# Last three slabs of each output stage run tile by tile; the normalisation of token tile 0 is moved ahead of the last half of tile 1

## The chip, the cores and the metric

The kernel runs as one program on one core of one Trainium2 chip. The metric is the device time of that program in microseconds (us). The core has five engines that the text names: TensorE (PE in the profile, PEld for its weight loads), VectorE (DVE), ScalarE (ACT), GpSimd (POOL) and SyncE (SP, which only issues DMAs). They run side by side and wait for each other through semaphores: an instruction raises a semaphore when it ends, and an instruction of another engine waits for the count.

## The reference

Six stages are applied one after the other to a sequence of 256 tokens of 1024 numbers in float32. Each stage ends with a sum into the residual stream and a normalisation, and its result is what the next stage starts from:

```
h = LN(a*h + mixer_ab(h))       stage "ab"      pooling and retention
h = LN(a*h + peer(h))           stage "peer0"   a = 4 ** 0.25
h = LN(a*h + mixer_c(h))        stage "c"       gated linear attention
h = LN(a*h + peer(h))           stage "peer1"
h = concat(16 meta tokens, h);  n = RMS(h)
h = h + mixer_s(n);  n = RMS(h) stage "s"       state space and short convolution
h = h + peer(n);  out = RMS(h)  stage "peer2"

LN(x)  = (x - mean(x)) * rsqrt(mean((x - mean(x))**2) + 1e-5) * g + b
RMS(x) = x * rsqrt(mean(x*x) + 1e-6) * g
```

`peer` scores 128 x 128 experts per token and keeps 16 for each of 8 heads; the kernel computes it densely, over all 128 blocks of 128 experts. Every stage closes with a product `y @ W_out` over 8 (ab, c), 16 (s) or 128 (peer) blocks of 128 rows of weights.

## The kernel before

**Slabs.** All weights are streamed from DRAM as slabs of 128 x 1024 float32 (512 KB). A slab passes through a ring of three slots (`SLOTS`). SyncE loads it into `ring` (`put`, in `sync_program`; it waits until the slot's previous slab has had its `w_lo` made). ScalarE rounds it into `w_hi` (`split_lead`, L807; it waits until TensorE has used the slab three before). GpSimd or VectorE makes the remainder `w_lo = ring - w_hi` (`split_rest`, L524): GpSimd in the mixer stages, in the query stage of a peer and in the first 67 of its 128 `u` slabs, VectorE in the rest of a peer. TensorE then computes each float32 product as three passes, hi*hi, hi*lo and lo*hi (`split_matmuls`, L573).

**Output stages.** In the closing product of a stage (`row_slab`, `rows`) a slab is one block of rows of `W_out`. Its other operand is `c_hi`, `c_lo`, the 128 x 256 coefficients of the slab, also split in two, by VectorE (`coef`, L1217, in the mixers; `coef_rest`, L1226, in a peer, where ScalarE writes `c_hi`). The result stands in four PSUM banks `acc[0..3]`: token tile 0 (tokens 0 to 127) in two halves of 512 columns, then token tile 1 in two halves. A slab is 12 matmuls: 2 tiles x 2 halves x 3 passes. A counter `used` rises when a slab's last matmul is done.

**The tail** (`row_tail`, L748). The last slabs of every output stage, numbered here end-3, end-2 and end-1, go in this order: all of end-3; tile 0 of end-2; tile 0 of end-1 (now tile 0 is complete: semaphore `tile_full`); tile 1, first half, of end-2 and end-1 (`tile_full` again); tile 1, second half, of end-2 and end-1 (`used`). Tile 0 is so complete 12 matmuls before the end.

**The normalisation.** VectorE (`layer_norm`, L1104) adds the residual to one half of one tile at a time (`residual(t, half)`, L1090), with a row sum; `minus_mean(t)` (L1114) makes the mean of a tile; ScalarE squares the centred halves with a row sum (`centred_squares`, L859, instructions at L874); VectorE's `centre` (L1122) then replaces the half in PSUM by (x - mean) * gain, `variance` (L1126) makes the variance, ScalarE takes the root (`std`, L857), VectorE inverts it (L1101) and `scale(t, half)` (L1131) writes the half of the new h. VectorE's order is written out by hand at L1134 to L1162. In it both tiles are centred before the first is scaled.

After stages s and peer2 (`RMS_AFTER`) the shorter `finish_rms` (L1164) takes the place of this: residual, squares by ScalarE (`tile_squares`, L878), `mean_square` (L1182, L1186), and `rms_norm` (L1197), which multiplies h by the inverse root and the gain into the work buffer, with both tensors read from SBUF. After peer1 both come: the layer norm, then the RMS norm that opens stage s; 16 meta tokens are normed on the way (`norm_meta`, L1207).

**Into the next stage.** ScalarE's order at a stage's end is written out in `finish` (L886): the squares and roots, mixed with `split_lead` of the next stage's first three slabs, here end, end+1 and end+2, and with `lead_x`, which rounds the transposed h into `x_hi` (L850). TensorE transposes the normed h (`transpose_x`, L650: four 128 x 128 blocks for each half of a tile, in the order in which the halves come), VectorE makes `x_lo` (`rest_x`, L1074), and the first slab of the next stage (`features`, L576 to L578 with `col` as the output) can start when the halves 0 of both tiles are there.

Of the kernel before, what the change touches and what calls it, by code (L numbers as in the profile page):

```python
# [31 lines left out]
NT = T // P  # L32
META = 16
TM = T + META
SLOTS = 3
# [110 lines left out]
class Kernel:  # L146


    def __init__(self, nc, ctx, dram, out, stages):
# [23 lines left out]
        def sem(name):  # L173
            self.sem_names.append(name)
            return ctx.enter_context(nc.semaphore(name))
# [40 lines left out]
        self.act_step = sem("act_step")  # L216
        self.h_part = sem("h_part_ready")
        self.tile_full = sem("tile_summed_in_psum")
        self.half_done = sem("half_of_slab_done")
        self.mean = sem("mean_ready")  # L220
        self.xt = sem("x_transposed")
        self.xhi = sem("x_hi_ready")
# [111 lines left out]
def view(t, at, *shape, p=P):  # L334

    n = int(np.prod(shape))
    v = t[0:p, at:at + n]
    if len(shape) == 1:
        return v
    names = "abcd"[:len(shape)]  # L340
    sizes = dict(zip(names[1:], shape[1:], strict=True))
    return v.rearrange(f"p ({' '.join(names)}) -> p {' '.join(names)}", **sizes)
# [226 lines left out]
class Tensor:  # L569
# [178 lines left out]
    def row_tail(self, end):  # L748

        k, pe = self.k, self.pe  # L750
        last = end - 1
        self.row_slab(Slab(end - SLOTS))

        def part(n, t, half):
            slot = n % SLOTS
            cut, cols = slice(t * P, (t + 1) * P), slice(half * 512, (half + 1) * 512)
            return self.split_matmuls(k.acc[t * 2 + half][:, :], (k.c_hi[slot][:, cut], k.c_lo[slot][:, cut]),
                                      (k.w_hi[slot][:, cols], k.w_lo[slot][:, cols]), False, n == last,
                                      skip_group_check=True)

        for n in (last - 1, last):
            pe.wait_ge(k.coef[n % SLOTS], k.rows_in_slot(Slab(n), 1))
            self.slab_ready(Slab(n))
            for half in range(2):
                ins = part(n, 0, half)
        ins.then_inc(k.tile_full, 1)
        for half in range(2):
            part(last - 1, 1, half).then_inc(*((k.used, 1) if half else (k.half_done, 1)))
            part(last, 1, half).then_inc(*((k.used, 1) if half else (k.tile_full, 1)))

    def row_stage(self, name, count, at=0, to=None):
        for n in range(at, count - SLOTS if to is None else to):
# [27 lines left out]
class Scalar:  # L800
# [85 lines left out]
    def finish(self, name, end):  # L886

        k, act = self.k, self.act
        after = k.stages[k.stages.index(name) + 1:][:1]
        act.activation(k.small[:, 46:47], k.small[:, 47:48], ACT.Sqrt)  # L890
        if after == ("s",):
            self.w.next(k.meta, 16)
            self.square(MixS(k).meta, 2 * NT)
            self.tile_std(NT)
        self.split_lead(Slab(end))
        if name in RMS_AFTER:
            for t in range(NT):
                self.tile_squares(t)
            if after:
                self.lead_x([0])  # L900
                self.split_lead(Slab(end + 1))
                self.lead_x([1])
                self.split_lead(Slab(end + 2))
            return
        eps = k.small[:, 49:50]
        if after != ("s",):
            for t in range(NT):
                self.centred_squares(t)
            for t in range(NT):
                self.tile_std(t, eps)  # L910
            self.split_lead(Slab(end + 1))
            self.lead_x([0])
            self.lead_x([1])
            self.split_lead(Slab(end + 2))
        else:
            for t in range(NT):
                self.centred_squares(t)
                if t:
                    self.tile_std(0, eps)
                self.split_lead(Slab(end + 1 + t))  # L920
            self.tile_std(1, eps)
            self.lead_meta()
            for t in range(NT):
                self.tile_squares(t)
            self.lead_x(range(NT), at=META)

    def peer(self, layer):
# [125 lines left out]
class Vector:  # L1053
# [50 lines left out]
    def layer_norm(self, slot, last, rms_next):  # L1104
        k, dve, own = self.k, self.dve, self.own
        gain, bias = view(k.big, G_AT[slot], D), view(k.big, G_AT[slot] + D, D)
        means = self.w.count(k.mean)

        def residual(t, half):
            self.add_residual(t, half, last, DN_ALPHA, sums=True)  # L1110

        def minus_mean(t):
            own.join()
            dve.tensor_scalar(k.small[:, 20 + t:21 + t], k.small[:, 16 + 2 * t:17 + 2 * t],  # L1114
                              k.small[:, 17 + 2 * t:18 + 2 * t], -1.0 / D, ALU.add, ALU.mult).then_inc(k.mean, 1)
            self.w.skip(k.mean, 1)

        def centre(t, half):
            self.w.next(k.sq)
            dve.wait_ge(k.mean, means + t + 1)  # L1120
            acc = k.acc[t * 2 + half][:, :]
            own.do(dve.scalar_tensor_tensor(acc, acc, k.small[:, 20 + t:21 + t], gain[:, half * 512:(half + 1) * 512],  # L1122
                                            ALU.add, ALU.mult))

        def variance(t):
            dve.tensor_scalar(k.small[:, 4 + t:5 + t], k.small[:, 40 + 2 * t:41 + 2 * t],  # L1126
                              k.small[:, 41 + 2 * t:42 + 2 * t], 1.0 / D, ALU.add, ALU.mult).then_inc(k.var, 1)

        def scale(t, half):
            cut, acc = slice(half * 512, (half + 1) * 512), k.acc[t * 2 + half][:, :]  # L1130
            dve.scalar_tensor_tensor(k.h[:, t, cut], acc, k.small[:, 12 + t:13 + t], bias[:, cut], ALU.mult, ALU.add)\  # L1131
               .then_inc(k.rms_in if rms_next else k.h_part, 1)

        residual(0, 0)  # L1134
        residual(0, 1)
        minus_mean(0)
        residual(1, 0)
        self.w.next(k.param[slot], 32)
        centre(0, 0)
        residual(1, 1)  # L1140
        minus_mean(1)
        centre(0, 1)
        variance(0)
        centre(1, 0)
        centre(1, 1)
        variance(1)
        own.join()
        self.inverse_std(0)
        scale(0, 0)
        scale(0, 1)  # L1150
        self.inverse_std(1)
        scale(1, 0)
        if rms_next:
            self.mean_square(0)
            scale(1, 1)
            self.rms_norm(0, 2)
            self.mean_square(1)
            self.rest_meta()
            self.rms_norm(1, 2)
        else:  # L1160
            scale(1, 1)
            self.w.skip(k.h_part, 4)  # L1162
# [520 lines left out]
class MixC:  # L1683
# [215 lines left out]
    def vector(self, e):  # L1899
# [69 lines left out]
        for group, (t, half) in enumerate(self.GROUPS):  # L1969
            w.next(m["c_state_psum"])  # L1970
            step = self.states_before(group)
            for n, bank in zip(self.chunks(t), self.outer_banks(t), strict=True):
# [9 lines left out]
                ins.then_inc(m["c_state"], 1)  # L1982
                step += 1
        finish(0)
        finish(1)
        first = k.first["c_out"]
        dve.wait_ge(k.evac, k.cols_before[first])
# [750 lines left out]
```

## Time and profile before

| what | value |
| --- | --- |
| median of 3 runs | 2937.74 us (2934.17 to 2943.93) |
| the profiled execution | 2932.24 us, of which 2930.4 us is the span from the first to the last instruction |
| busy share of the span | PE 98%, PEld 89%, DVE 67%, ACT 53%, POOL 31% |
| granted TensorE clock, mean | 0.993 |
| DMA | 515 MB, 176 GB/s, engines busy 55% of the span |
| the chain that ended last | PE 89%, DVE 4%, POOL 2%, ACT 2%, issue 2% |

TensorE is busy nearly all the time, and the chain of work that ended last lies on it for 89% of the span. What does not lie on it is short stretches. Five of them are the joints between the stages, where the normalisation stands between the last matmul of one stage and the first of the next; a sixth is the end. A granted clock of 1.00 means 2.4 GHz, 0.50 means 1.2 GHz.

### The profile page before, as it was taken

The numbers are of one execution on the slowest core, as the hardware profiler recorded it, in microseconds if no ns is written. First come the engines' busy times: TensorE is split into PE (matmuls) and PEld (weight loads), VectorE is DVE, ScalarE is ACT, GpSimd is POOL, SyncE is SP. The second block draws the span as 40 slices with busy tenths as digits, with TensorE's granted clock in tenths as the row PEclk, the third lists the DMA queues.
The fourth block names the chain that finished last, engine by engine and source line by source line (L and its number), as shares of the span: only waits on it lengthen the run. The fifth ranks groups of instructions, "written<-read, shape, count | busy, mean of one in ns | idle before, by whom it ended". The sixth has DMA issues, their size and how long they took to land.

```text
span 2930.4 us, 59400 instructions
## 1 busy us (share of the span) xinstructions
PE 2859.1 (98%) x21369; PEld 2615.1 (89%) x21369; DVE 1957.5 (67%) x3366; ACT 1559.2 (53%) x2555; POOL 923.0 (31%) x369
## 2 busy tenths in 40 slices
PE   8899999999998989999999999899999999999999
PEld 7899999888888879999998888789799999988887
DVE  4388577787555645957778855675629757788655
ACT  4444544676555544454467755554644544577554
POOL 3689600000004757980000000255779820000000
PEclk9999999999999999999999999999999999999999
DMA  6566655555754446665555575433465655555654
GB/s 217 157 183 185 185 168 170 173 177 175 239 193 151 144 126 184 180 186 172 171 173 172 179 233 195 151 124 128 155 191 179 187 174 171 173 172 178 206 193 162
DMA packets 146463, 515.19 MB, mean 176 GB/s; under 512 B 17552, under 2 KB 18576, under 8 KB 146336
## 3 DMA queue, kind: packets, MB, share of 16 engines
q1 hardware_dynamic: 146336, 513.46, 54.8%
q8 instruction: 84, 1.38, 0.2%
q14 instruction: 43, 0.35, 0.0%
HBM read 509.20 MB, written 4.19 MB: 175 GB/s over the span
## 4 chain that ended last, share of the span: by engine, by line
PE 89%; DVE 4%; POOL 2%; ACT 2%; issue 2%; DMA 0%; SPq 0%; DVEq 0%; ACTq 0%; POOLq 0%
PE col L576 15%; PE col L578 15%; PE col L577 15%; PE acc L576 13%; PE acc L578 12%; PE acc L577 12%; POOL w_lo L527 2%; PE col L709 2%; PE acc L709 2%; PE acc L669 1%; DVE work L1929 1%; ACT w_hi L815 1%; DVE work L2386 0%; ACT work L874 0%; PE acc L2197 0%
## 5 line engine op out<-in xcount | busy, mean ns | idle before, releaser
L527 POOL TENSOR_TENSOR w_lo<-ring,w_hi 128x1024 fp32r<-128x1024 f32 x365 | 922.8, 2539 | 1440.6 <-ACT w_hi L815 1439.7
L815 ACT ACTIVATE w_hi<-ring 128x1024 fp32r<-128x1024 f32 x941 | 993.3, 1056 | 534.3 <-PE acc L578 449.4
L576 PE MATMUL col<-x_hi,w_hi 128*128 128x256 f32 (+1 forms) x3976 | 1128.1, 284 | 11.9 <-DVE x_lo L1074 6.0
L577 PE MATMUL col<-x_lo,w_hi 128*128 128x256 f32 (+1 forms) x3976 | 1121.9, 282 | 0.0
L578 PE MATMUL col<-x_hi,w_lo 128*128 128x256 f32 (+1 forms) x3976 | 1121.2, 282 | 0.0
L527 DVE TENSOR_TENSOR w_lo<-ring,w_hi 128x1024 fp32r<-128x1024 f32 x576 | 704.4, 1223 | 370.8 <-ACT w_hi L815 367.4
L576 PEld LDWEIGHTS col<-x_hi,w_hi 128*128 128x128 f32 x3976 | 753.0, 189 | 16.7 <-issue 10.2
L578 PEld LDWEIGHTS col<-x_hi,w_lo 128*128 128x128 f32 x3976 | 754.2, 190 | 0.0
L577 PEld LDWEIGHTS col<-x_lo,w_hi 128*128 128x128 f32 x3976 | 750.0, 189 | 0.7
L576 PE MATMUL acc<-w_hi,c_hi 128*128 128x512 f32 x1664 | 655.0, 394 | 4.7 <-POOL w_lo L527 2.1
L578 PE MATMUL acc<-w_hi,c_lo 128*128 128x512 f32 x1664 | 649.2, 390 | 0.0
L577 PE MATMUL acc<-w_lo,c_hi 128*128 128x512 f32 x1664 | 648.3, 390 | 0.0
L822 ACT ACTIVATE work<-col 128x256 f32 (+1 forms) x464 | 178.3, 384 | 733.9 <-PE col L578 733.9
L576 PEld LDWEIGHTS acc<-w_hi,c_hi 128*128 128x128 f32 x1664 | 312.9, 188 | 69.4 <-issue 4.0
L578 PEld LDWEIGHTS acc<-w_hi,c_lo 128*128 128x128 f32 x1664 | 312.6, 188 | 66.0
L577 PEld LDWEIGHTS acc<-w_lo,c_hi 128*128 128x128 f32 x1664 | 313.0, 188 | 63.1
L1230 DVE TENSOR_TENSOR c_lo<-work,c_hi 128x256 fp32r<-128x256 f32 x390 | 165.4, 425 | 14.3 <-ACT c_hi L979 14.0
L979 ACT ACTIVATE c_hi<-work 128x256 fp32r (+1 forms) x384 | 153.8, 401 | 0.0
L1237 DVE MAX8 work<-work 128x8 f32<-128x128 f32 (+1 forms) x144 | 35.4, 321 | 166.1 <-ACT work L936 165.8
L1363 DVE SCALAR_TENSOR_TENSOR work<-acc,work 128x512 f32 (+1 forms) x96 | 61.9, 686 | 97.1 <-PE acc L709 97.1
L1352 DVE TENSOR_TENSOR h_tok<-mask_i,pairs_of_gate 128x2048 f16<-128x2048 f16 x96 | 123.6, 1287 | 0.0
L984 ACT ACTIVATE h_tok<-iota_fp,neg_i 128x128 f16<-128x128 f16 x384 | 121.9, 388 | 0.2
(294 smaller groups left out, 1876.3 us busy)
## 6 DMA issues: line engine op xcount, KB each, us to landing
ring<-in_u SPq DMA_DIRECT2D x384, 512.0 KB, 3.6
ring<-in_v SPq DMA_DIRECT2D x384, 512.0 KB, 3.5
ring<-in_wq SPq DMA_DIRECT2D x48, 512.0 KB, 3.6
ring<-in_s_in SPq DMA_DIRECT2D x21, 512.0 KB, 3.2
ring<-in_c_in SPq DMA_DIRECT2D x16, 512.0 KB, 3.7
ring<-in_s_out SPq DMA_DIRECT2D x16, 512.0 KB, 3.2
ring<-in_s_gate SPq DMA_DIRECT2D x12, 512.0 KB, 3.2
ring<-in_s_conv SPq DMA_DIRECT2D x12, 512.0 KB, 3.2
```

Of the source, the lines that this page charges most:

```text
L527: eng.tensor_tensor(k.w_lo[s.slot][:, :], k.ring[s.slot][:, :], k.w_hi[s.slot][:, :].bitcast(F32), ALU.subtract).then_inc(k.lo[s.slot], 1)
L576: pe.matmul(out, a[0], b[0], start=start, stop=False, **kw)
L577: pe.matmul(out, a[0], b[1], start=False, stop=False, **kw)
L578: return pe.matmul(out, a[1], b[0], start=False, stop=stop, **kw)
L709: ins = pe.matmul(banks[t // HALF][:, t % HALF * EARLY:(t % HALF + 1) * EARLY], k.oh1[:, t, :], k.oh2[:, n, t, :], start=n == 0, stop=n == ...
L815: act.activation(k.w_hi[s.slot][:, :], k.ring[s.slot][:, :], ACT.Copy).then_inc(k.hi[s.slot], 1)
L822: act.activation(dst, src, func).then_inc(k.evac, 1)
L979: act.activation(k.c_hi[s.slot][:, :], act_of[:, s.index(values), :], ACT.Copy).then_inc(k.coef_h, 1)
L984: act.activation(k.oh1[:, t, :], k.iota_b[:, :], ACT.Abs, bias=k.neg_i1[:, at])\
L1230: dve.tensor_tensor(k.c_lo[s.slot][:, :], src, k.c_hi[s.slot][:, :].bitcast(F32), ALU.subtract).then_inc(k.coef[s.slot], 1)
L1352: dve.tensor_tensor(k.oh2.rearrange("p n t (i two) -> p n t i two", two=2), mask.unsqueeze(1).to_broadcast(shape), k.gate[:, bass.ds(b.ind ...
L1363: ins = dve.scalar_tensor_tensor(part, banks[half][:, :].rearrange("p (t i) -> p i t", t=HALF), 1.0 / GATE_UNIT, part, ALU.mult, ALU.mult)
```

## The change

In the tail all three last slabs now run tile 0 first, and then tile 1 half by half, all three slabs in each half. Tile 0 is complete 18 matmuls before the end. TensorE needs tile 0 of end-1 right after 12 matmuls of the tail, where before it came after 18. The slab end-3 is now released only three matmuls into the last half. The semaphore `half_done` goes.

VectorE now finishes tile 0 (centre, variance, centre, inverse root, scale) ahead of centring tile 1; only the residual and the mean of tile 1's last half stand between. ScalarE takes the root of tile 0 right after its squares, and `split_lead(end)` follows this root, where it came first of all before. Before stage s, `split_lead(end+1)` now comes after the root of tile 1 and ahead of the RMS squares, and `split_lead(end+2)` after the RMS squares. After the stages s and peer2, `split_lead(end)` comes between the squares of tile 0 and those of tile 1.

```diff
     def row_tail(self, end):
+        slabs = range(end - SLOTS, end)
         last = end - 1
-        self.row_slab(Slab(end - SLOTS))
...
-        for n in (last - 1, last):
+        for n in slabs:
             pe.wait_ge(k.coef[n % SLOTS], k.rows_in_slot(Slab(n), 1))
             self.slab_ready(Slab(n))
             for half in range(2):
                 ins = part(n, 0, half)
         ins.then_inc(k.tile_full, 1)
         for half in range(2):
-            part(last - 1, 1, half).then_inc(*((k.used, 1) if half else (k.half_done, 1)))
-            part(last, 1, half).then_inc(*((k.used, 1) if half else (k.tile_full, 1)))
+            for n in slabs:
+                ins = part(n, 1, half)
+                if half:
+                    ins.then_inc(k.used, 1)
+            if not half:
+                ins.then_inc(k.tile_full, 1)
...
     def finish(self, name, end):
-        self.split_lead(Slab(end))
         if name in RMS_AFTER:
-            for t in range(NT):
-                self.tile_squares(t)
+            self.tile_squares(0)
+            self.split_lead(Slab(end))
+            self.tile_squares(1)
...
-        eps = k.small[:, 49:50]
+        for t in range(NT):
+            self.centred_squares(t)
+            self.tile_std(t, k.small[:, 49:50])
+            if t == 0:
+                self.split_lead(Slab(end))
+        self.split_lead(Slab(end + 1))
         if after != ("s",):
-            for t in range(NT):
-                self.centred_squares(t)
-            for t in range(NT):
-                self.tile_std(t, eps)
-            self.split_lead(Slab(end + 1))
             self.lead_x([0])
             self.lead_x([1])
             self.split_lead(Slab(end + 2))
         else:
-            for t in range(NT):
-                self.centred_squares(t)
-                if t:
-                    self.tile_std(0, eps)
-                self.split_lead(Slab(end + 1 + t))
-            self.tile_std(1, eps)
             self.lead_meta()
             for t in range(NT):
                 self.tile_squares(t)
+            self.split_lead(Slab(end + 2))
             self.lead_x(range(NT), at=META)
...
     def layer_norm(self, slot, last, rms_next):
         def centre(t, half):
-            self.w.next(k.sq)
-            dve.wait_ge(k.mean, means + t + 1)
+            if half == 0:
+                self.w.next(k.sq)
+                dve.wait_ge(k.mean, means + t + 1)
...
         def variance(t):
+            self.w.next(k.sq)
...
         centre(0, 0)
+        variance(0)
+        centre(0, 1)
         residual(1, 1)
         minus_mean(1)
-        centre(0, 1)
-        variance(0)
-        centre(1, 0)
-        centre(1, 1)
-        variance(1)
-        own.join()
         self.inverse_std(0)
         scale(0, 0)
         scale(0, 1)
+        centre(1, 0)
+        variance(1)
+        centre(1, 1)
         self.inverse_std(1)
         scale(1, 0)
```

## Rows read from the trace of the kernel before

**Rows 1.** Busy time by stretch, five joints: stretch, length, PE, PEld, DVE, ACT, POOL, clock, DMA.

```profile
93.70:103.00 9.30, 3.44 (x17) 3.23 (x17) 8.30 (x18) 6.21 (x14) 2.38 (x1) 0.82 0.20 54
902.80:912.10 9.30, 3.30 (x16) 3.09 (x17) 8.30 (x18) 6.22 (x14) 2.37 (x1) 0.82 0.18 53
1065.10:1074.30 9.20, 3.67 (x16) 3.27 (x16) 8.20 (x18) 5.86 (x14) 2.36 (x1) 0.63 0.22 63
1874.10:1887.60 13.50, 4.47 (x24) 3.64 (x24) 12.21 (x29) 10.43 (x27) 4.71 (x2) 0.62 0.35 117
2118.00:2123.90 5.90, 2.63 (x16) 1.69 (x17) 5.33 (x12) 4.90 (x12) 1.25 (x1) 1.00 0.23 70
```

**Rows 2.** Timeline, tail of ab: start, us, engine, line, operation [idle before, releaser].

```profile
86.53 2.39 POOL L527 TENSOR_TENSOR w_lo<-ring,w_hi 128x1024 fp32r<-128x1024 f32 x1 [0.79 <-ACT w_hi L815]
86.58 2.62 DVE L1223 TENSOR_TENSOR c_lo<-work,c_hi 128x256 fp32r<-128x256 f32 x1
...
89.27 0.49 PE L576 MATMUL acc<-w_hi,c_hi 128*128 128x512 f32 x1
...
94.18 0.68 DVE L1090 SCALAR_TENSOR_TENSOR acc<-h_tok,acc 128x512 f32<-128x512 f32 x1
```

**Rows 3.** Timeline, tail of peer0 and joint to stage c.

```profile
894.39 0.39 PE L576 MATMUL acc<-w_hi,c_hi 128*128 128x512 f32 x1
...
896.83 0.42 DVE L1230 TENSOR_TENSOR c_lo<-work,c_hi 128x256 fp32r<-128x256 f32 x1
...
902.33 0.39 PE L578 MATMUL acc<-w_hi,c_lo 128*128 128x512 f32 x1
...
903.34 0.68 DVE L1090 SCALAR_TENSOR_TENSOR acc<-h_tok,acc 128x512 f32<-128x512 f32 x1
...
904.24 0.75 DVE L1122 SCALAR_TENSOR_TENSOR acc<-acc,small,work 128x512 f32<-128x512 f32 x1
...
905.17 1.57 DVE L1122 SCALAR_TENSOR_TENSOR acc<-acc,small,work 128x512 f32<-128x512 f32 x2
...
907.78 3.30 PE L650 MATMUL acc<-ident,h_tok 128*128 128x128 f32 x16 [5.07 <-DVE h_tok L1131]
...
908.49 1.41 DVE L1131 SCALAR_TENSOR_TENSOR h_tok<-acc,small,work 128x512 f32<-128x512 f32 x2
...
912.11 0.36 PE L576 MATMUL col<-x_hi,w_hi 128*128 128x256 f32 x1 [1.02 <-DVE x_lo L1074]
```

**Rows 4.** Timeline, tail of stage c.

```profile
1058.07 2.39 POOL L527 TENSOR_TENSOR w_lo<-ring,w_hi 128x1024 fp32r<-128x1024 f32 x1 [0.33 <-ACT w_hi L815]
...
1065.60 0.68 DVE L1090 SCALAR_TENSOR_TENSOR acc<-h_tok,acc 128x512 f32<-128x512 f32 x1
```

**Rows 5.** Timeline, end of peer1 and joint to stage s.

```profile
1870.55 1.27 DVE L1207 SCALAR_TENSOR_TENSOR work<-work,small 16x1024 f32<-16x1024 f32 x1
...
1874.96 0.68 DVE L1090 SCALAR_TENSOR_TENSOR acc<-h_tok,acc 128x512 f32<-128x512 f32 x1
...
1877.66 1.04 ACT L815 ACTIVATE w_hi<-ring 128x1024 fp32r<-128x1024 f32 x1
...
1879.39 0.63 ACT L874 ACTIVATE work<-h_tok 128x512 f32<-128x512 f32 x1 [0.33 <-DVE h_tok L1131]
...
1880.96 0.20 DVE L1182 TENSOR_TENSOR small<-small 128x1 f32<-128x1 f32 x1
...
1882.11 1.41 DVE L1197 SCALAR_TENSOR_TENSOR work<-h_tok,small,work 128x512 f32<-128x512 f32 x2
```

**Rows 6.** Timeline, tail of stage s and joint to peer2.

```profile
2110.82 2.67 DVE L1223 TENSOR_TENSOR c_lo<-work,c_hi 128x256 fp32r<-128x256 f32 x1
...
2117.95 0.69 DVE L1090 SCALAR_TENSOR_TENSOR h_tok<-h_tok,acc 128x512 f32<-128x512 f32 x1
...
2118.75 1.41 DVE L1197 SCALAR_TENSOR_TENSOR work<-h_tok,small,work 128x512 f32<-128x512 f32 x2
```

**Rows 7.** Busy time by stretch (columns as in Rows 1), early in stage c.

```profile
924.21:927.62 3.41, 3.41 (x18) 3.41 (x17) 0.00 (x0) 0.14 (x1) 3.30 (x2) 0.50 0.70 204
```

More of the change, by code:

```diff
@@ L218, in __init__ @@
         self.tile_full = sem("tile_summed_in_psum")
-        self.half_done = sem("half_of_slab_done")
         self.mean = sem("mean_ready")
```

## The prediction

> **What bounds the kernel now.** I read the page's first lines, then the chain of waits, then the busy time by stretch, then the timelines of the joints. The page says that TensorE is busy 98% of the span and carries 89% of the chain that ended last. So a change to the normalisation can only act where TensorE stands idle, and the reader is to look at how much there is of that. The stretches between the last matmul of a stage and the first of the next are 9.30, 9.30, 9.20, 13.50 and 5.90 us long [rows 1], 47.2 us in all. In them VectorE is busy 8.30 of 9.30 us: it is VectorE's chain of small steps that ends last there, with ScalarE's squares between. The end of peer2 is a sixth such stretch. That is 1.8% of the time at stake, of which an edit to the order moves a part.
>
> I call the joints A (ab to peer0), B (peer0 to c), C (c to peer1), D (peer1 to s), E (s to peer2), and the end F.
>
> **The tail: what TensorE gets.** In B the tail's 36 matmuls run without a gap from 894.39 to 902.33 [rows 3], 0.2268 us from one to the next. Tile 0 is now complete 18 instead of 12 matmuls before the end, 6 x 0.2268 = 1.36 us earlier, if TensorE is not held up. But tile 0 of the last slab now stands after 12 matmuls, 2.72 us, instead of after 18, 4.08 us. So the slab's `w_lo` and `c_lo` must be ready 1.36 us sooner, and nothing in the change makes them so: `split_lead(end-1)` still waits until slab end-4 has been used. Stage by stage:
>
> - B: `c_lo` of the last slab ends at 896.83 + 0.42 = 897.25 [rows 3]; TensorE can go on about 0.06 later and would want it at 894.39 + 2.72 = 897.11. It stands for 0.2 us. D and F run the same loop: 0.2 us each.
> - A: `c_lo` runs 86.58 to 89.20, TensorE takes it up at 89.27 [rows 2], already its 19th matmul of the tail, so the first was at about 85.2 and the 13th would be at 87.9. It stands for 1.36 us: tile 0 is complete no sooner, and TensorE ends 1.36 us later.
> - C: here `w_lo` is last, 1058.07 + 2.39 = 1060.46 [rows 4]. TensorE's last matmul ends at about 1065.05 [rows 1], so the 36 began at 1056.7, and the 13th would be at 1059.44. It stands for 1.1 us and ends that much later; tile 0 gains 0.3.
> - E: `c_lo` ends at 2110.82 + 2.67 = 2113.49 [rows 6], as in A: 1.36 us later.
>
> **The layer norms: what VectorE gets (A, B, C).** In the old order the residual of tile 1's last half (B: 903.34) is followed by a mean, centre and variance of tile 0, centres and variance of tile 1, and four scales, which end at 908.49 + 1.41 = 909.90 [rows 3]. In the new one the centre and the variance of tile 0 stand before that residual. They take 0.93 us, from the start of one centre (904.24) to that of the next (905.17) [rows 3]. About 0.09 comes back, because the reciprocal of tile 1 now follows a centre and not a scale: 0.84 us off this part. Behind it, TensorE had all 16 transposes to do in one run of 3.30 us (0.21 each [rows 3]), and the first matmul came 912.11 - 909.90 = 2.21 us after the last scale. Now 8 of them are done early. From the scale before last, which ends 0.67 us before the last, come 4 transposes (about 0.8 to 1.15 us), a rounding of 0.6 and an `x_lo` of 0.7 and a hand-over: 1.6 to 1.95 us after the last scale, 0.26 to 0.6 saved; I take 0.43. So a joint gains 0.84 + 0.43 = 1.27 us, less what the residual of the last half starts later:
>
> - B: TensorE ends at 902.33 + 0.39 + 0.2 = 902.92; VectorE comes from `centre(0,1)` at 903.17 by the spacings above, where it was 903.34. Gain 1.27 + 0.17, 1.4 us (1.2 to 1.6).
> - A: it was 94.18 [rows 2]. TensorE now ends at 95.0, and since tile 0 comes no sooner, variance and centre of tile 0 (0.93) end at about 95.26: 1.08 later. Gain 0.2 us (0 to 0.4).
> - C: it was 1065.60 [rows 4]; now TensorE ends at 1066.15 and VectorE is free at 1066.38: 0.78 later. Gain 0.5 us (0.3 to 0.7).
>
> The squares of tile 0 and `split_lead(end)` now lie on ScalarE beside TensorE's last matmuls and cost nothing; `split_lead(end)` (1.04 us [rows 5]) waits for the late release of slab end-3, 1.36 us before TensorE's end, and is over before the mean of tile 1 comes. GpSimd's `w_lo` of slab end is ready some 5 us before the first matmul of the next stage, and the reload of its ring slot starts about 4 to 7 us later than before; the covers are the joint itself and that slab end+3 is split only after the next stage's first column. One increment less on TensorE costs nothing.
>
> **D, before stage s.** VectorE is in `norm_meta` until 1870.55 + 1.27 = 1871.82 [rows 5]; tile 0's residual started when that ended, so an earlier tile 0 is no use. The residual of the last half goes from 1874.96 [rows 5] to 1876.04, for variance and centre now stand ahead of it. Its mean comes at 1877.03, ScalarE's two squares (0.81 each with the accumulator read) end at 1878.66, the variance at 1879.35. In the old program ScalarE began the RMS squares of tile 0 at 1879.39 [rows 5]. In the new order the root of tile 1 (1879.37) and `split_lead(end+1)`, 0.95 us of issue, stand before them: they start at 1880.72 and end at 1882.26. There `mean_square`, L1182, which ran at 1880.96 [rows 5], can come at 1882.29. But GpSimd's `w_lo` of end+1 now runs from about 1880.68 to 1883.05.
>
> Does GpSimd hold VectorE up? In rows of before it does: the subtraction that makes `c_lo` takes 0.42 us in peer0 [rows 3] and 2.62 and 2.67 us in A and E [rows 2, 6], where it begins 0.05 us after GpSimd's 2.39 us and ends 0.28 us after it. In all of them VectorE reads two tensors from SBUF. L1182 does so too, and L1197 as well; that L1197 meets GpSimd, no row shows. I take it that both wait. The Trainium skill says so (SBUF — State Buffer, "Who interferes with whom": a VectorE instruction with two SBUF inputs shuts out, or is shut out by, a GpSimd instruction that reads SBUF, whoever is first, for its whole length); by this rule the change loses in D and E, and the `c_lo` rows agree with it.
>
> So L1182 ends at about 1883.1 instead of 1881.16 and `rms_norm`, 1882.11 [rows 5], comes 2.0 us later, with all behind it. D loses 2.0 us, 1.2 without the lock. `split_lead(end+2)` now comes after tile 1's root, and its GpSimd part at about 1887.1, 0.2 us after the last L1197 has begun; were GpSimd first, that would be another 2.4 us.
>
> **E, before peer2.** The residual of the last half follows TensorE's end: 2117.95 [rows 6] becomes 2119.31, so the first L1197 is ready at 2120.10 instead of 2118.75 [rows 6]. ScalarE's `split_lead(end)` now follows the root of tile 0 (2118.3) and GpSimd works from 2119.54 to 2121.93. L1197 then ends about 2122.5 instead of 2120.8: 1.7 us more. E loses 3.05 us, 1.35 without the lock, up to 4.8 if the clock is low behind the longer wait.
>
> **F** ends after TensorE's end, 0.2 us later.
>
> **The sum.** -0.2 (A) - 1.4 (B) - 0.5 (C) + 2.0 (D) + 3.05 (E) + 0.2 (F) = +3.15 us on the profiled execution of 2932.24 us. That one lies below the median of the runs, 2937.74; the sum moves both alike: 2935.4 profiled, 2940.9 as a median. With both ends of each term: -0.4 - 1.6 - 0.7 + 1.2 + 1.35 + 0 = -0.15, and 0 - 1.2 - 0.3 + 4.4 + 4.8 + 0.2 = +7.9.
>
> **Rivals.**
>
> *No lock on L1182 and L1197.* D +1.2, E +1.35, sum +0.65: 2938.4. For it: VectorE's instructions with one operand in PSUM overlap with GpSimd here without loss. Against it: the `c_lo` rows. Chance 0.2.
>
> *The tail is not held up.* If the last slab's parts come 1.36 us sooner than the rows say, A and C gain as B does, 1.4 us each, and E loses only the lock at most: -4.2 + 2.0 + 0 to 1.7, about -1.5: 2936.2. The rows of A, C and E speak against it. Chance 0.1.
>
> *Slower: the clock stays low into the next stage.* TensorE's granted clock in the joints was 0.82, 0.82, 0.63 and 0.62 [rows 1], so it falls in them, and it was back at 1.00 when the next stage began. The joints now have another pattern, two bursts of transposes with pauses. If the low stretch ends after the first matmul, each costs half its length at most: one early in stage c is 3.41 us long with TensorE busy throughout [rows 7], 1.7 us. At all five joints 8.5 us, with the 3.15 together +11.7: 2949.4. It decides from the point where the low stretch outlasts the pause. Against it: joint E, where pauses are short, had 1.00. Chance 0.08.
>
> *Faster.* To win over 8.8 us, the five joints would have to shrink by a fifth. No row offers it; chance 0.04, for what I have not seen. The forecast itself keeps 0.58.
>
> **How the numbers follow.** A measurement of this kernel can tell about 0.3%, 8.8 us, from no change. Forecast, no lock and no hold-up lie within it: 0.88; slower takes 0.08, faster 0.04. The likeliest case's own range is 2937.6 to 2945.6. The three runs lie 3.6 us below to 6.2 above their median; with the hold-up rival and that scatter the range is 2932 to 2949.
>
> **What would show it.** In the changed profile: in A and E the 13th matmul of the tail waits 1.4 us for `c_lo`, in C 1.1 us for `w_lo`, in B, D and F 0.2; the joint B is 1.2 to 1.6 us shorter from TensorE's end on; `mean_square` in D and the first L1197 in E end right after GpSimd's `w_lo`, L1197 taking some 2.4 us. I am wrong if tile 0 in A or E is complete over 1 us before its old place, if L1197 takes 0.75 us beside a running GpSimd, or if the next stages differ in length.

## The result: 0.15% slower

The changed kernel takes 2941.49 us (median of 22 runs, 2936.57 to 2944.08); the kernel before takes 2935.89 (median of 22 runs, 2931.57 to 2943.93; the first three of them gave the 2937.74 from which the forecast started). The ratio is 1.0015, with a 95% interval from 1.0009 to 1.0021. That is 4.4 us, from 2.6 to 6.2; it is not the quotient of the two medians, which lie 5.6 us apart. Forecast were 3.15 us, with a range of 2932 to 2949 for the time. So the change costs time, but the totals alone do not tell the forecast 3.15 us from what was measured. The traces do tell what was missing in it.

The two profiled executions lie further apart, 2932.24 and 2943.36 us with spans of 2930.4 and 2941.6, because the one of before is among its fastest. For the account I cut each trace at the joints: a joint runs from the end of the last matmul of a stage's tail to the start of the first matmul of the next stage, a stage is what lies between two joints (ab counts from its first matmul on). Lengths in us:

| | ab | A | peer0 | B | c | C | peer1 | D | s | E | peer2 | F |
| --- | --- | --- | --- | --- | --- | --- | --- | --- | --- | --- | --- | --- |
| before | 80.7 | 9.33 | 799.8 | 9.39 | 152.9 | 9.32 | 799.7 | 13.58 | 230.2 | 6.01 | 799.7 | 6.84 |
| changed | 85.4 | 7.53 | 802.2 | 7.60 | 151.9 | 7.47 | 802.0 | 14.94 | 232.7 | 8.06 | 802.2 | 6.84 |

The joints together are 2.0 us shorter and the stages 13.3 us longer, 11.2 in sum, the difference of the two spans to 0.1 us. Of the 13.3, 3.4 are in the middle of ab, where the clock was low for 6.8 us at 62 us, ahead of every changed instruction, in this execution and not in that of before. The rest lies where the change acts, and this is how the trace shows it.

**The tails.** Timeline of the changed kernel, the last slabs of ab, c and s (start, us, engine, line, operation, idle time before it and its releaser):

```profile
89.80 2.59 DVE L1222 TENSOR_TENSOR c_lo<-work,c_hi 128x256 fp32r<-128x256 f32 x1
...
92.44 0.50 PE L575 MATMUL acc<-w_hi,c_hi 128*128 128x512 f32 x1 [1.14 <-DVE c_lo L1222]
...
1059.20 2.37 POOL L526 TENSOR_TENSOR w_lo<-ring,w_hi 128x1024 fp32r<-128x1024 f32 x1 [0.33 <-ACT w_hi L818]
...
1061.72 0.47 PE L575 MATMUL acc<-w_hi,c_hi 128*128 128x512 f32 x1 [0.97 <-POOL w_lo L526]
...
2118.80 0.47 PE L575 MATMUL acc<-w_hi,c_hi 128*128 128x512 f32 x1 [1.22 <-POOL w_lo L526]
```

TensorE stands idle for 1.14, 0.97 and 1.22 us in the middle of the tail, behind the last slab's remainder. With the 0.39 us of the matmul before it and less the usual 0.227 from matmul to matmul, the tails are 1.30, 1.13 and 1.38 us longer; 1.36, 1.1 and 1.36 were forecast. In A the row answers to the `c_lo` of [rows 2].

**The joints.** The changed kernel, the five joints A to E (stretch, length, PE, PEld, DVE, ACT, POOL, granted clock, DMA share, GB/s), which answer to [rows 1]:

```profile
98.22:105.75 7.53, 3.29 (x17) 2.44 (x17) 6.84 (x16) 5.74 (x12) 4.71 (x2) 0.82 0.28 95
907.96:915.57 7.61, 3.29 (x18) 2.44 (x17) 6.92 (x16) 5.82 (x12) 4.71 (x2) 0.77 0.21 70
1067.44:1074.91 7.47, 3.22 (x17) 2.36 (x17) 6.85 (x16) 5.74 (x12) 4.72 (x2) 0.84 0.29 90
1876.90:1891.84 14.94, 4.53 (x25) 3.67 (x25) 12.67 (x29) 10.98 (x26) 7.33 (x3) 0.65 0.21 71
2124.50:2132.57 8.07, 3.95 (x18) 3.18 (x17) 6.93 (x12) 5.07 (x12) 3.63 (x2) 0.67 0.35 95
```

And the timeline of joint B, which answers to [rows 3]:

```profile
903.99 0.70 DVE L1088 SCALAR_TENSOR_TENSOR acc<-h_tok,acc 128x512 f32<-128x512 f32 x1 [1.82 <-PE acc L577]
...
908.09 0.69 DVE L1088 SCALAR_TENSOR_TENSOR acc<-h_tok,acc 128x512 f32<-128x512 f32 x1
...
910.00 1.32 PE L649 MATMUL acc<-ident,h_tok 128*128 128x128 f32 x8 [2.03 <-DVE h_tok L1131]
...
912.14 1.41 DVE L1131 SCALAR_TENSOR_TENSOR h_tok<-acc,small,work 128x512 f32<-128x512 f32 x2
912.95 1.97 PE L649 MATMUL acc<-ident,h_tok 128*128 128x128 f32 x8 [1.63 <-DVE h_tok L1131]
...
915.57 0.55 PE L575 MATMUL col<-x_hi,w_hi 128*128 128x256 f32 x1 [0.65 <-DVE x_lo L1072]
```

TensorE's tail ended at 907.96. The residual of the last half comes 0.13 us later, where before it came 0.63 after the end, and the last scale ends 5.59 us after the end (912.14 + 1.41 = 913.55), where before it was 7.19. The transposes come in two bursts of eight, each after a pause, and the second burst takes 1.97 us, the first 1.32.

**What the forecast had priced at nothing.** The first 5 us of the next stage behind each joint, the changed kernel and then the kernel before (same columns; a row of the same five joints each):

```profile
105.75:110.75 5.00, 5.00 (x26) 5.00 (x27) 1.05 (x2) 0.93 (x2) 2.37 (x1) 0.58 0.52 141
915.57:920.57 5.00, 5.00 (x30) 5.00 (x31) 3.77 (x9) 3.69 (x4) 2.37 (x1) 0.67 0.42 117
1074.91:1079.91 5.00, 5.00 (x26) 5.00 (x27) 1.05 (x2) 0.93 (x1) 2.37 (x1) 0.56 0.58 154
1891.84:1896.84 5.00, 5.00 (x28) 5.00 (x29) 1.69 (x6) 0.21 (x1) 0.20 (x1) 0.68 0.36 108
2132.57:2137.57 5.00, 5.00 (x24) 5.00 (x25) 1.04 (x2) 0.78 (x1) 3.41 (x2) 0.51 0.44 120
```

```profile
102.96:107.96 5.00, 5.00 (x42) 5.00 (x43) 1.05 (x2) 1.98 (x3) 2.87 (x2) 1.00 0.47 158
912.11:917.11 5.00, 5.00 (x42) 5.00 (x43) 4.62 (x4) 1.84 (x2) 2.40 (x1) 1.00 0.41 120
1074.37:1079.37 5.00, 5.00 (x42) 5.00 (x43) 1.05 (x2) 2.26 (x3) 2.85 (x2) 1.00 0.51 139
1887.68:1892.68 5.00, 5.00 (x40) 5.00 (x41) 1.93 (x6) 1.06 (x1) 0.52 (x1) 1.00 0.02 3
2123.93:2128.93 5.00, 5.00 (x43) 5.00 (x43) 1.05 (x2) 1.99 (x3) 3.97 (x3) 1.00 0.58 158
```

The reader is to see the clock, 0.51 to 0.68 against 1.00, and the matmuls begun, 24 to 30 against 40 to 43. The low clock is paid behind the joint, in a stretch where TensorE has no pause that would hide it. In A, B and C the joint is shorter than before; in D and E it is longer, and the low stretch that begins in it is longer too (13.7 us in place of 10.2 in D; 10.2 in place of none in E). In E TensorE's longest pause was 1.64 us before, and is 3.15 us now, since it waits for the locked L1196 shown below. The kernel before:

```profile
2119.55 1.32 PE L650 MATMUL acc<-ident,work 128*128 128x128 f32 x8 [1.64 <-DVE work L1197]
```

The peers are 2.3 to 2.5 us longer; 0.3 of that is the hold-up in their tails.

**The lock.** Timeline of joints D and E of the changed kernel, which answer to [rows 5, 6]:

```profile
1882.95 2.35 POOL L526 TENSOR_TENSOR w_lo<-ring,w_hi 128x1024 fp32r<-128x1024 f32 x1 [1.51 <-ACT w_hi L818]
...
1884.50 0.82 DVE L1181 TENSOR_TENSOR small<-small 128x1 f32<-128x1 f32 x1 [1.38 <-ACT work L877]
...
2124.71 2.35 POOL L526 TENSOR_TENSOR w_lo<-ring,w_hi 128x1024 fp32r<-128x1024 f32 x1 [6.05 <-ACT w_hi L818]
...
2125.34 2.93 DVE L1196 SCALAR_TENSOR_TENSOR work<-h_tok,small,work 128x512 f32<-128x512 f32 x2
...
2127.66 1.97 PE L649 MATMUL acc<-ident,work 128*128 128x128 f32 x8 [3.15 <-DVE work L1196]
```

L1181, an addition of one column, takes 0.82 us in place of 0.15 to 0.20 and ends with GpSimd (1885.30, its end at 1885.32). The two L1196 take 2.93 us in place of 1.41 and the first of them, 2.27 us long, ends behind GpSimd (2127.06).

### The profile page after: what moved, and what is told of

The parts are those of the page before. It is cut to its first block, busy times and chain, and to the rows that moved or that the text cites. A ratio compares the mean times of both kernels' runs of the same rounds, so it can differ in the third digit from the quotient of the medians.

```text
span 2941.6 us, 59388 instructions
## 1 busy us (share of the span) xinstructions
PE 2872.2 (98%) x21369; PEld 2622.5 (89%) x21369; DVE 1952.4 (66%) x3366; ACT 1560.1 (53%) x2555; POOL 923.8 (31%) x369
## 3 DMA queue, kind: packets, MB, share of 16 engines
q8 instruction: 84, 1.38, 0.2%
## 4 chain that ended last, share of the span: by engine, by line
PE 88%; DVE 5%; POOL 3%; ACT 2%; issue 2%; DMA 0%; SPq 0%; DVEq 0%; ACTq 0%; POOLq 0%
PE col L575 15%; PE col L577 15%; PE col L576 15%; PE acc L575 12%; PE acc L577 12%; PE acc L576 12%; POOL w_lo L526 3%; PE col L708 2%; PE acc L708 2%; PE acc L668 1%; DVE work L1928 1%; ACT w_hi L818 1%; PE acc L2196 0%; DVE work L2385 0%; DVE acc L1121 0%
## 5 line engine op out<-in xcount | busy, mean ns | idle before, releaser
L575 PEld LDWEIGHTS col<-x_hi,w_hi 128*128 128x128 f32 x3976 | 755.8, 190 | 13.7 <-issue 7.7
L1229 DVE TENSOR_TENSOR c_lo<-work,c_hi 128x256 fp32r<-128x256 f32 x390 | 165.2, 424 | 13.7 <-ACT c_hi L977 13.4
```

The lines of the kernel that those rows point to most:

```text
L575: pe.matmul(out, a[0], b[0], start=start, stop=False, **kw)
L1229: dve.tensor_tensor(k.c_lo[s.slot][:, :], src, k.c_hi[s.slot][:, :].bitcast(F32), ALU.subtract).then_inc(k.coef[s.slot], 1)
```

## The experiments

The theory was: the change costs by TensorE's hold-ups in three tails, by the lock in D and E, and by a low clock carried into the next stage, and it wins in the layer norm's order. The rivals were that one of these is harmless, and that the low clock behind the joints is chance. Times are medians of 5 to 12 runs where no other number is given; the ratio is to 21 or 23 runs of the kernel before on the same chip, and, as above, it is not the quotient of the medians.

**Order alone.** The changed kernel with the tail of before.

```diff
-        for n in slabs:
+        self.row_slab(Slab(end - SLOTS))
+        for n in (last - 1, last):
             pe.wait_ge(k.coef[n % SLOTS], k.rows_in_slot(Slab(n), 1))
             ...
```

> The tail of before with VectorE's and ScalarE's new orders. Theory (the change costs through TensorE being held up in the tail, through the GpSimd lock before peer2 and through a low clock carried into the next stage): the hold-ups go, so TensorE passes the 13th and 19th matmul of the tails of ab, c and s as before (no wait over 0.4 us); but tile 0 is complete only 12 matmuls before the end, so the residual of tile 1's last half starts about 1.7 us after TensorE's end and not 0.1, and the joints A, B, C are about 8.6 to 9.0 us (changed kernel 7.5, before 9.3). Before peer2 the first L1197 begins before GpSimd, and the second is locked. Time within 0 to +5 us of before. Rival (the tail is harmless and the new orders themselves cost): the time is that of the changed kernel, +5.6 us, or more.

Measured: 2943.39 us, ratio 1.0019 (1.0010 to 1.0028). No wait stands in the tails of ab, c and s, and joints A, B, C are 8.87, 8.97 and 8.89 us. So the mechanism is as expected, and the price isn't: +7.0 us in the medians, over the +5 of the theory and on the rival's side. The trace offers two reasons. In the first 5 us behind the joints the clock was 0.59, 0.50, 0.71, 1.00 and 0.70 in this profile, so the low clock does not need the new tail. And taking the hold-up away wins nothing in A and C: there a joint is 1.4 us longer for a tail 1.3 or 1.1 us shorter. Over all six, the joints are 4.9 us longer than the changed kernel's and the tails 4.7 us shorter: beside the new orders, the new tail costs nothing in sum, as the rival says. In E, GpSimd came between the two last steps of tile 0 (L1193 here), and the second waited:

```profile
2127.39 3.51 DVE L1193 SCALAR_TENSOR_TENSOR work<-h_tok,small,work 128x512 f32<-128x512 f32 x2
...
2127.78 2.58 POOL L527 TENSOR_TENSOR w_lo<-ring,w_hi 128x1024 fp32r<-128x1024 f32 x1 [5.69 <-ACT w_hi L815]
```

**Tail alone.** The kernel before with the new tail.

```diff
-        self.row_slab(Slab(end - SLOTS))
-        for n in (last - 1, last):
+        for n in slabs:
             pe.wait_ge(k.coef[n % SLOTS], k.rows_in_slot(Slab(n), 1))
             ...
```

> The new tail with the old orders of VectorE and ScalarE. split_lead(end), still first on ScalarE, now waits for the late release of slab end-3, and tile 0's squares queue behind it. Theory: hold-ups of 1.36, 0.2, 1.1, 0.2, 1.36, 0.2 us in the six tails (4.4 us), tile 0's squares in B begin about 0.8 us later than before, before peer2 about 3 us later; time 7 to 12 us above before. Rival (the new tail is harmless): within 3 us of before.

Measured: 2950.98 us, ratio 1.0047 (1.0034 to 1.0061), +14.6 us in the medians: the theory's side, and more than its 7 to 12. ScalarE before peer2 (start, us, line, wait):

```profile
2130.06 1.06 ACT L818 ACTIVATE w_hi<-ring 128x1024 fp32r<-128x1024 f32 x1 [7.16 <-PE acc L577]
2131.03 0.61 ACT L877 ACTIVATE work<-h_tok 128x512 f32<-128x512 f32 x1
```

The split of the next stage's first slab waits 7.16 us for TensorE, and tile 0's squares queue behind it until 2131.03, 0.35 us before the tail's end (2131.38). Joint E is 8.78 us long; A, B and C are 9.95. The hold-ups are 1.3, 0.3, 1.1, 0.3, 1.4 and 0.3 us, close to the expected. The new tail without the new orders is the worst of all: they belong together. The surplus over 12 us fits the low clock, 0.53 to 0.59 behind four of the five joints, but no run takes it away here.

**TensorE kept busy.** The changed kernel with added matmuls in the joints.

```diff
-BUSY = {"ab": (0, 0, 12), "peer0": (0, 0, 0), "c": (0, 0, 0), "peer1": (0, 0, 0), "s": (0, 0, 0), "peer2": (0, 0, 0)}
+BUSY = {"ab": (0, 0, 12), "peer0": (16, 12, 5), "c": (16, 12, 5), "peer1": (16, 12, 5), "s": (72, 0, 5), "peer2": (24, 0, 6)}
```

> The changed kernel with added matmuls on TensorE (a bf16 product into a free PSUM bank, nothing read from it) in the five joints: 16, 12 and 5 before, between and after the transposes in A, B, C, 72 and 5 in D, 24 and 6 in E. Theory (the clock falls in the joints and stays low into the next stage, 3 to 5 us at half speed each): the granted clock in and right behind the joints is 1.00, the first column of the next stage comes about 2 us sooner after its first matmul (5.0 us in the changed kernel's profile, 2.9 before) at the four or five joints, time 6 to 10 us below the changed kernel, so at or below before. Rival (the low clock behind the joints in that one profile is chance and costs the median nothing): time as the changed kernel's, +5.6 us, or above it by what the added matmuls delay.

Measured: 2936.58 us, ratio 1.0002 (0.9993 to 1.0011): 4.9 us below the changed kernel's median (by the two ratios 0.13%, 3.8 us), short of the 6 to 10 expected, and level with the kernel before. Three of the joints, and the stages' first 5 us behind them (columns as above):

```profile
95.20:102.30 7.10, 6.27 (x50) 4.66 (x48) 6.87 (x16) 5.95 (x12) 4.72 (x2) 1.00 0.27 84
1872.40:1886.90 14.50, 11.72 (x101) 9.59 (x101) 12.61 (x29) 10.84 (x26) 6.93 (x3) 1.00 0.23 74
2119.60:2127.10 7.50, 5.88 (x46) 4.34 (x45) 6.92 (x12) 4.90 (x12) 3.62 (x2) 1.00 0.29 84
```

```profile
102.26:107.26 5.00, 5.00 (x42) 5.00 (x43) 1.04 (x2) 2.06 (x3) 2.88 (x2) 1.00 0.53 170
1886.93:1891.93 5.00, 5.00 (x40) 5.00 (x41) 1.94 (x6) 1.06 (x1) 1.13 (x2) 1.00 0.31 105
2127.11:2132.11 5.00, 5.00 (x42) 5.00 (x43) 1.05 (x2) 2.00 (x3) 3.97 (x3) 1.00 0.58 150
```

The clock is 1.00 in all five joints and behind them, the peers are 800.1, 800.0 and 800.0 us long again, and the joints A to C shrink by another 0.4 to 0.5 us since the second burst of transposes runs at full clock (1.32 us in A in place of 1.97). The first column of the next stage comes 1.5 to 2.2 us sooner after its first matmul at A, C, D and E (3.12 us in place of 5.00 at A), as expected, but at B it comes later, 7.15 us in place of 5.03: there a lock returned that had gone in the changed kernel (see the last section). Stage c is 155.8 us long in place of 151.9, with 17.0 us of low clock in it in place of 10.1; whether the latter is chance, no run here shows. So the low clock, in the joints and behind them, costs the changed kernel some 4 to 5 us in the totals.

**One SBUF input.** The changed kernel, the RMS norm's last step with a PSUM bank in the gain's place.

```diff
-                                     k.small[:, 12 + t:13 + t], view(k.big, G_AT[slot], D)[:, cut],
+                                     k.small[:, 12 + t:13 + t], k.acc[t * 2 + half][:, :],
```

> The changed kernel, but the RMS norm's last step (L1196 there) multiplies by the tile's own PSUM bank and not by the gain in SBUF, so it leaves out the gain: one SBUF input in place of two. Theory (the lock needs two SBUF inputs): before peer2 the first L1196 takes 0.75 us although GpSimd makes w_lo beside it (2.2 us in the changed kernel), and the joint E is 1.5 us shorter (8.06 to about 6.5 us). Rival (VectorE is held up by GpSimd whatever its second operand): it ends after GpSimd as in the changed kernel, E unchanged.

Measured: 2938.28 us, a single run; the kernel leaves out the gain. Timeline of joint E:

```profile
2122.00 2.36 POOL L526 TENSOR_TENSOR w_lo<-ring,w_hi 128x1024 fp32r<-128x1024 f32 x1 [6.07 <-ACT w_hi L818]
...
2122.63 1.40 DVE L1196 SCALAR_TENSOR_TENSOR work<-h_tok,small,acc 128x512 f32<-128x512 f32 x2
2123.95 0.43 DVE L1181 TENSOR_TENSOR small<-small 128x1 f32<-128x1 f32 x1
```

Both L1196 run in 1.40 us in the middle of GpSimd's work, and joint E is 6.28 us long in place of 8.06, a little more than the 1.5 expected. TensorE's longest pause in it is again 1.64 us and the clock in the joint 1.00, which is part of the gain: kept busy, with the lock in place, E was 7.5 us long. L1181, still with two SBUF inputs, waits again and ends with GpSimd (2124.36). So it is the second SBUF input that decides for L1196.

**The kernel before, kept busy.** Only `BUSY` is changed.

```diff
+BUSY = {"ab": (0, 0, 12), "peer0": (40, 0, 4), "c": (40, 0, 4), "peer1": (40, 0, 4), "s": (68, 0, 4), "peer2": (12, 6, 4)}
```

> The kernel before with added matmuls in its joints (40 and 4 in A, B, C, 68 and 4 in D, 12, 6 and 4 in E), nothing else. Theory (in the kernel before the low clock lay inside the joints, in the transposes, and was over when the next stage began, so it cost little): the clock in the joints is 1.00, the 16 transposes take about 2.2 us in place of 3.3, the joints A, B, C shrink by 0.3 to 1.2 us, the stages keep their lengths (peers 799.7 to 800.1), time 1 to 4 us below before. Rival (added matmuls win whatever the kernel, so the changed kernel's recovery says nothing of the change): time 5 us or more below before.

Measured: 2934.80 us, ratio 0.9987 (0.9978 to 0.9995): 2.05 us below by the medians, as the theory said (by the ratio 3.8 us, 1.5 to 6.5, which does not quite shut out the rival's 5). Joints A to C are 8.68, 8.75 and 8.67 us (0.65 less each), D 13.30, E 6.02, and the peers stay at 799.7 to 799.9. The clock was 1.00 in four joints; in D it was 0.93, and 0.85 in the 5 us behind it. So in this kernel the low clock costs about 2 us, inside the joints. The changed kernel kept busy stands at +0.2 to its own runs of before, this one at -2.05: with TensorE kept busy on both sides the change costs about 2.2 us by the medians. The ratios, 1.0002 and 0.9987, say 4.4 us, as much as without added matmuls; the totals do not settle it. The traces of this pair give +2.7 us for joints and tails together.

**Is it chance where the clock is low?** Both kernels unchanged, one more profile each.

> The kernel before, unchanged, a second profile. Theory (the low clock of the joints lies inside them in this kernel and seldom reaches the next stage): in at least 4 of the 5 joints the first 5 us of the next stage have a granted clock of 0.95 or more, the three peers are 799.7 us long each. Rival (whether it reaches over is chance in either kernel): 2 joints or more with less, and one peer or more of 801.5 us or more.

> The changed kernel, unchanged, a second profile. Theory (the low clock reaches over the joint's end in this kernel as a rule): in at least 4 of the 5 joints the first 5 us of the next stage have a granted clock under 0.8, the three peers are 801.5 to 802.5 us long each. Rival (chance): 2 joints or more at 0.95 or more, one peer or more of 800.2 us or less.

The kernel before again (2936.93 us), then the changed kernel again (2939.96 us), the first 5 us behind the joints A to E:

```profile
106.26:111.26 5.00, 5.00 (x27) 5.00 (x28) 1.05 (x2) 1.05 (x2) 2.38 (x1) 0.61 0.45 142
917.14:922.14 5.00, 5.00 (x42) 5.00 (x43) 4.63 (x4) 1.91 (x2) 2.40 (x1) 1.00 0.41 121
1079.50:1084.50 5.00, 5.00 (x42) 5.00 (x43) 1.05 (x2) 2.26 (x3) 2.85 (x2) 0.99 0.43 134
```

```profile
1891.09:1896.09 5.00, 5.00 (x28) 5.00 (x29) 1.72 (x6) 0.24 (x1) 0.20 (x1) 0.68 0.32 108
2131.26:2136.26 5.00, 5.00 (x42) 5.00 (x43) 1.05 (x2) 1.90 (x3) 3.93 (x3) 1.00 0.48 131
```

D and E of the kernel before show 1.00 too; A, B, C of the changed one 0.50, 0.52 and 0.58. Over both profiles of each, the low clock reaches over the joint's end in 1 of 10 joints of the kernel before and in 9 of 10 of the changed kernel. It is the rule and not chance, but not without exception: where it reached over in the kernel before, peer0 was 801.5 us long, and where it did not in the changed one, peer2 was 800.1, against the theory's even lengths in both. The other peers were 799.7 us twice in the kernel before, and 802.6 and 801.9 in the changed one.

**A version with the causes taken out.** The changed kernel's layer norm, its tail in the peers alone, ScalarE's order of before ahead of peer2, `split_lead(end+1)` behind the RMS squares ahead of s, and added matmuls.

```diff
     def row_stage(self, name, count, at=0, to=None):
-            self.row_tail(self.k.first[name] + count)
+            self.row_tail_by_slab(self.k.first[name] + count)     # the tail of before
...
         if name in RMS_AFTER:
-            self.tile_squares(0)
             self.split_lead(Slab(end))
-            self.tile_squares(1)
+            for t in range(NT):
+                self.tile_squares(t)
...
-        self.split_lead(Slab(end + 1))
         if after != ("s",):
+            self.split_lead(Slab(end + 1))
...
-            self.split_lead(Slab(end + 2))
+            self.split_lead(Slab(end + 1))
             self.lead_x(range(NT), at=META)
+            self.split_lead(Slab(end + 2))
```

> The changed kernel's layer norm and its tail in the peers, with the tail of before in ab, c and s, ScalarE's order of before ahead of peer2, split_lead(end+1) behind the RMS squares ahead of s, and added matmuls in the joints (28, 12, 4 in A and C, 16, 12, 4 in B, 64, 4 in D, 12, 6, 4 in E). Theory (each cause costs what the rows say): no hold-up over 0.3 us, A and C 8.4 us with tails 1.36 and 1.1 us shorter, B 7.1, D about 13.0 (14.55 with the added matmuls alone), E 6.0 with its tail 1.36 shorter; time 4 to 5 us below the changed kernel with added matmuls, so about 2932, below both kernels. Rival (hold-ups and the lock are hidden by something else, the clock was all): time as that of the changed kernel with added matmuls, 2936 to 2937.

Measured: 2932.22 us, ratio 0.9988 (0.9979 to 0.9996). The joints A, B, D, E:

```profile
95.33:103.76 8.43, 7.45 (x61) 5.72 (x59) 8.20 (x18) 7.01 (x15) 4.73 (x2) 1.00 0.26 73
903.88:911.03 7.15, 6.15 (x50) 4.56 (x47) 6.92 (x16) 6.01 (x12) 4.73 (x2) 1.00 0.23 74
1873.91:1886.85 12.94, 10.75 (x92) 8.73 (x93) 12.00 (x29) 10.19 (x26) 4.61 (x2) 1.00 0.12 42
2115.78:2121.80 6.02, 5.05 (x40) 3.57 (x37) 5.41 (x12) 5.01 (x12) 1.28 (x1) 1.00 0.26 81
```

Every joint is where the theory put it (8.4, 7.1, 13.0, 6.0), and the median is 4.4 us below the changed kernel kept busy, where the joints and tails of the two traces give 4.2. The win lies in E (2.9 us) and D (1.6); in A and C the tails without a hold-up are paid back by joints 1.35 us longer, as with the order alone. The lock and the hold-up of E are not taken apart here. It is faster than the kernel before and than the changed one. Whether it beats the kernel before kept busy is open: the medians differ by 2.6 us in its favour, the two ratios lie on top of each other.

## Why the prediction came out right, and where it was wrong

The time lay in the range, the change within 0.3% and on the slower side, as forecast. The steps without the clock held, term by term (joint and tail together, us; measured in the one pair of profiles):

| | forecast | measured | worked out as |
| --- | --- | --- | --- |
| A | -0.2 | -0.5 | 7.53 - 9.33 + 1.30 |
| B | -1.4 | -1.5 | 7.60 - 9.39 + 0.3 (peer0 of the kernel kept busy less that of before) |
| C | -0.5 | -0.7 | 7.47 - 9.32 + 1.13 |
| D | +2.0 | +1.7 | 14.94 - 13.58 + 0.3 |
| E | +3.05 | +3.4 | 8.06 - 6.01 + 1.38 |
| F | +0.2 | +0.3 | 6.84 - 6.84 + 0.3 |
| sum | +3.15 | +2.7 | |

The traces of the pair kept busy give +2.7 for the same. The upper end of the range follows from no sum: 2945.6 and the scatter of 6.2 give 2951.8, and not 2949.

- *The tail is held up* was right in all three places and in size. The rival that it is not held up falls.
- *The lock* was right, and the rival without it falls. That L1197 (L1196 in the changed kernel) meets GpSimd was in no row of before; the experiment with the PSUM bank shows what decides. The Trainium skill's rule (SBUF — State Buffer, "Who interferes with whom": two SBUF inputs contend with a GpSimd instruction that reads SBUF) agrees with it for this three-operand form too: 2.93 us for the two against 1.40. D came 0.3 us cheaper than forecast.
- *The layer norms* gain a little more than the 0.84 + 0.43 us: the joints A to C are 1.80, 1.79 and 1.85 us shorter.
- *The step that failed* is the one that let the clock return in time. "It was back at 1.00 when the next stage began" was read off one profile and carried over, and the rival "the clock stays low into the next stage" had a chance of 0.08. It is what happened, and one of the prediction's own signs of being wrong, that the next stages differ in length, was seen. It was priced at most at 1.7 us a joint; the peers lost 2.0 to 2.2 beyond their hold-up in the first pair of profiles, 6.3 in all, and 2.9 in all in the second pair. Its whole price of 8.5 us was not reached in the totals. Two things in the traces set it off: the kernel before pays in some joints too, and stage c did not pay in the first pair. Both profiles of the kernel before have 3.4 us of low clock 12 us into c [rows 7], and neither profile of the changed kernel has it. How much of the difference of the totals the clock makes stays open: 5.6 - 2.2 = 3.4 us by the medians, none by the ratios, and 4.4 to 5.6 less the 2.7 of joints and tails, so 1.7 to 2.9, by the traces.

So 2940.9 came out with a part missing, and that it lies within 0.6 us of 2941.49 is luck: the median from which the forecast started lay 1.85 us above that of the 22 runs, and from 2935.89 the same sum gives 2939.0. What sets off the low clock and how long it lasts is not settled. In A of the profiles it fell 4.6 us after the tail's end before and 4.9 us in the changed kernel, and lasted 3.4 and 6.8 us, while the first matmul came 1.8 us sooner after the tail's end. In the second profiles it fell 3.0 and 3.1 us after the tail's end and lasted 10.2 us in both kernels.

## What to carry to other kernels

A shorter pause can be worth less than its length when the clock falls in it: look at the granted clock of the first microseconds behind the pause, in more than one profile, and try TensorE kept busy in it before its order is tuned. Finishing one tile sooner asks the last operands sooner as well, so read when they are ready before counting the matmuls that are brought forward; in A and C what the joint won by the earlier tile was nearly all paid back in the tail. And moving a GpSimd instruction needs a look at every VectorE instruction with two SBUF inputs that it now lies beside.

## What the runs showed of the hardware that was not expected

- A lock went away by itself. In stage c an operation on 128 x 8 numbers with two SBUF inputs follows the joint; before, it came 0.33 us after GpSimd's start and waited, in the changed kernel it came just ahead of it. Both engines in the kernel before, then in the changed kernel:

```profile
912.75 2.40 POOL L527 TENSOR_TENSOR w_lo<-ring,w_hi 128x1024 fp32r<-128x1024 f32 x1 [2.17 <-ACT w_hi L815]
913.08 2.10 DVE L1905 TENSOR_TENSOR work<-work 128x8 f32<-128x8 f32 x1
```

```profile
916.53 0.16 DVE L1904 TENSOR_TENSOR work<-work 128x8 f32<-128x8 f32 x1
916.57 2.37 POOL L526 TENSOR_TENSOR w_lo<-ring,w_hi 128x1024 fp32r<-128x1024 f32 x1 [1.48 <-ACT w_hi L818]
```

  The first column of c left PSUM 5.0 us after the first matmul (920.60) in place of 7.0 (919.08), though the clock was lower. It is so in both profiles of either kernel, and in the changed kernel kept busy the lock is back: GpSimd is first there, L1904 takes 2.27 us and the first column comes after 7.15. Stage c as a whole does not follow it: it is shorter in the changed kernel in the first pair of profiles, 151.9 against 152.9 us, and not in the second, 153.5 against 153.0, where it has 18.4 us of low clock against 13.6.
- The lock went to whoever was first, on both sides: in D of the changed kernel GpSimd's next split begins at 1889.20 beside a running L1196 and takes 2.84 us in place of 2.35.
- Each execution has its own low stretches: in the middle of ab, ahead of any changed instruction, the clock was low for 6.8 us in one of the two profiles of either kernel, and stage ab differs by 3.3 us between the kernel before and its second profile (80.7 and 84.0).
